# A 16x16 base inverse per head taken from VectorE to GpSimd by way of DRAM, and the value convolution put early in the turn

**Trace summary.** The page is one execution under the profiler, slowest core; times in us unless marked ns, Lnnn a source line. Parts: engine busy times, 40 slices in busy tenths (PEclk is TensorE's granted clock), DMA queues, the critical chain, the costliest instruction groups (busy, mean ns, idle before and its releaser), DMA issues. The chain is left out here.

```text
span 692.7 us, 9762 instructions; the slowest of 8 cores (685.2 to 692.7 us)
## 1 busy us (share of the span) xinstructions
PE 603.4 (87%) x3402; PEld 456.0 (66%) x3402; DVE 475.5 (69%) x1297; ACT 265.1 (38%) x648; POOL 171.8 (25%) x130
## 2 busy tenths in 40 slices
PE   1768199959977999999999999999999999999974
PEld 1433199847743678777877778878877887575531
DVE  1678879959423058678888888788788888875122
ACT  2635150413332266346444463463454525222110
POOL 0107459185001115224032141230230302001000
PEclk9989599989987999999999999999999999999998
DMA  8956000003345555103013031030020200739472
GB/s 259 327 176 187 0 1 0 1 4 57 107 116 183 156 182 152 62 1 121 32 51 103 1 92 62 1 123 31 7 86 1 101 22 1 215 120 273 155 234 100
DMA packets 23330, 67.65 MB, mean 98 GB/s; under 512 B 7409, under 2 KB 8241, under 8 KB 22258
## 3 DMA queue, kind: packets, MB, share of 16 engines
q1 hardware_dynamic: 22480, 65.93, 30.7%
q10 hardware_dynamic: 802, 1.10, 0.6%
HBM read 65.02 MB, written 0.56 MB: 95 GB/s over the span
## 5 line engine op out<-in xcount | busy, mean ns | idle before, releaser
L175 PE MATMUL ps<-hH,wH 128*128 128x512 f32 (+1 forms) x320 | 132.0, 412 | 1.6 <-PEq L1049 1.4
L177 PE MATMUL ps<-hH,wL 128*128 128x512 f32 (+1 forms) x320 | 118.6, 370 | 0.0
L176 PE MATMUL ps<-hL,wH 128*128 128x512 f32 (+1 forms) x320 | 118.2, 369 | 0.0
L170 POOL TENSOR_TENSOR wL<-raw,wH 128x1024 fp32r<-128x1024 f32 x27 | 64.5, 2388 | 162.4 <-ACT wH L165 162.3
L175 PEld LDWEIGHTS ps<-hH,wH 128*128 128x128 f32 x320 | 60.8, 190 | 10.9 <-issue 4.9
L177 PEld LDWEIGHTS ps<-hH,wL 128*128 128x128 f32 x320 | 60.3, 188 | 10.7
L1603 ACT ACTIVATE xs<-ps,cols 128x128 f32<-128x128 f32 x56 | 20.6, 368 | 118.5 <-PE ps L1456 118.4
L176 PEld LDWEIGHTS ps<-hL,wH 128*128 128x128 f32 x320 | 60.9, 190 | 4.3
L175 PE MATMUL ps<-wH,hH 128*128 128x512 f32 x64 | 26.9, 420 | 17.4 <-DVE p L844 17.4
L1781 DVE SCALAR_TENSOR_TENSOR kc<-cin_k,cw,kc 128x1024 f32<-128x1024 f32 x24 | 30.8, 1282 | 12.9 <-ACT kc L1536 12.4
L1729 POOL TENSOR_TENSOR dec<-dec,cst 128x128 f32<-128x128 f32 x8 | 3.6, 456 | 141.4 <-ACT dec L1581 141.4
(11 more groups left out here) (372 smaller groups left out, 1372.2 us busy)
## 6 DMA issues: line engine op xcount, KB each, us to landing
raw<-in_w_dram SPq DMA_DIRECT2D x63, 512.0 KB, 4.8
xr<-in_x_dram SPq DMA_DIRECT2D x8, 512.0 KB, 11.9
wada<-in_wada_dram SPq DMA_DIRECT2D x4, 1024.0 KB, 12.3
rg<-g_scratch SPq DMA_DIRECT2D x8, 512.0 KB, 6.8
gtan<-in_wgate_dram SPq DMA_DIRECT2D x8, 512.0 KB, 5.1
ada_low<-in_wada_dram SPq DMA_DIRECT2D x2, 1024.0 KB, 14.8
ada_high<-in_wada_dram SPq DMA_DIRECT2D x2, 1024.0 KB, 20.9
kc<-in_w_dram SPq DMA_DIRECT2D x4, 512.0 KB, 9.3
```

Of the source, the lines that this page charges most:

```text
L170: ins = eng.tensor_tensor(lo, raw_of(t), hi.bitcast(F32), ALU.subtract)
L175: pe.matmul(dst, lh, rh, start=first, stop=False)
L176: pe.matmul(dst, lh, rl, start=False, stop=False)
L177: return pe.matmul(dst, ll, rh, start=False, stop=last)
```

**Old kernel.**

| before | value |
|---|---|
| time, median of 3 | 696.98 us (695.47 to 697.61) |
| profiled execution, slowest core's span | 692.7 us (cores 685.2 to 692.7) |
| PE busy | 603.4 us (87%) |
| DVE busy | 475.5 us (69%) |
| ACT busy | 265.1 us (38%) |
| POOL busy | 171.8 us (25%) |
| granted TensorE clock, mean of each core | 0.957 to 0.968 |
| DMA | 23330 packets, 67.65 MB, mean 98 GB/s |

**Task.**

```python
def gated_delta_rule(q, k, v, g, beta):          # b=1, l=1024, h=8, dk=dv=128
    ...
    kk = jnp.einsum('nbhid,nbhjd->nbhij', kc, kc)
    tmat = jnp.eye(CHUNK) + jnp.where(strict, bc[..., :, None] * kk * decay, 0.0)
    u = triangular_solve(tmat, vc * bc[..., None], lower=True, unit_diagonal=True)
    w = triangular_solve(tmat, kc * (bc * jnp.exp(gc))[..., None], lower=True, unit_diagonal=True)
    ...
    def step(state, inp):
        v_new = u_i - jnp.einsum('bhcd,bhde->bhce', w_i, state)
        o = q_dec @ state + attn @ v_new
        state = state * g_last + k_dec^T @ v_new
```

**Patch.** Each head has 8 chunks of 8 blocks, so 64 systems of 16x16. N is written to an image in DRAM whole, and the 64 diagonal blocks are read back with one system on each of 64 partitions. GpSimd forms the inverses there by 28 short instructions and two copies. ScalarE makes the turned copy. Both results are written into two further DRAM images, zero off the blocks from the start, and these images are read back whole into Y and X. `blocks_system`, `blocks_inverse`, `substitution`, `spread` and `first_y` on VectorE are gone. The convolution taps of v go from the slots of levels 2 and 3 to slots 2, 6 and 8, its tanh to slot 9 and its SiLU to slot 11. ScalarE's split of the tiles (`split_hi`) goes from slots 5, 10 to 1, 11.

```diff
+NSYS = NT * P // SUB
+IMAGE_BLOCK = SUB * P + SUB
...
+        def image_rows(img):
+
+            return img.rearrange("(n x) -> n x", n=NT)[:, 0:P * P].rearrange("n (p f) -> p n f", f=P)
+
+        def image_blocks(img):
+
+            return img.rearrange("(s x) -> s x", s=NSYS)[:, 0:SUB * P].rearrange("s (r f) -> s r f", f=P)[:, :, 0:SUB]
...
+            V_TAPS, V_TANH, V_SILU = (2, 6, 8), 9, 11
...
+                    def store_system(h):
+                        for g in range(NQ):
+                            sp.wait_ge(a_free[g], a_no(h, ST_KK) + 1)
+                        if h:
+                            sp.wait_ge(S["n_moved"], 32 * h)
+                        sp.dma_start(image_rows(n_img), N_[:, :, :]).then_inc(S["n_moved"], 16)
+
+                    def load_system(h):
+                        sp.wait_ge(S["n_moved"], 32 * h + 16)
+                        if h:
+                            sp.wait_ge(S["inv_step"], INV_STEPS * h)
+                        sp.dma_start(sysN[:, :, :], image_blocks(n_img)).then_inc(S["n_moved"], 16)
+
+                    def store_inverse(h):
+
+                        sp.wait_ge(S["inv_step"], INV_STEPS * (h + 1))
+                        sp.wait_ge(S["y_moved"], 32 * h + 16)
+                        sp.dma_start(image_blocks(y_img), sysY[:, :, :]).then_inc(S["y_moved"], 16)
+                        sp.wait_ge(S["inv_turned"], h + 1)
+                        sp.wait_ge(S["x_moved"], 32 * h + 16)
+                        sp.dma_start(image_blocks(x_img), sysX[:, :, :]).then_inc(S["x_moved"], 16)
+
+                    def load_inverse(h):
+                        sp.wait_ge(S["y_moved"], 32 * h + 32)
+                        if h >= 2:
+                            sp.wait_ge(S["ap_full"], NT * (h - 1))
+                        sp.dma_start(Y[h % 2][:, :, :], image_rows(y_img)).then_inc(S["y_moved"], 16)
+                        sp.wait_ge(S["x_moved"], 32 * h + 32)
+                        if h:
+                            for g in range(NQ):
+                                sp.wait_ge(y_lev[g], (NL - 1) * h)
+                        sp.dma_start(X[:, :, :], image_rows(x_img)).then_inc(S["x_moved"], 16)
...
                             if l == 1:
-                                pe.wait_ge(y_first[g], h + 1)
+                                pe.wait_ge(S["y_moved"], 32 * h + 48)
...
-                            if l == 2:
-                                pe.wait_ge(x_done[g], 2 * h + 2)
+                            if l == 1:
+                                pe.wait_ge(S["x_moved"], 32 * h + 48)
+                            elif l == 2:
+                                pe.wait_ge(x_done[g], h + 1)
...
+                            if b < HEADS and s == 13:
+                                turned_inverse(b)
...
-                                if s in ((5, 10, 17) if t + 1 < HEADS else (5,)):
-                                    split_hi(act, (tile + 2, tile_of_turn(t + 1), tile_of_turn(t + 1) + 1)[(5, 10, 17).index(s)])
+                                if s in ((1, 11, 17) if t + 1 < HEADS else (1,)):
+                                    split_hi(act, (tile + 2, tile_of_turn(t + 1), tile_of_turn(t + 1) + 1)[(1, 11, 17).index(s)])
...
+                    def inverse(h):
+
+                        n0 = INV_STEPS * h
+                        if h:
+                            pool.wait_ge(S["y_moved"], 32 * h)
+                            pool.wait_ge(S["inv_turned"], h)
+                        pool.tensor_copy(sysY[:, :, :], eyeS[:, :, :]).then_inc(S["inv_step"], 1)
+                        pool.wait_ge(S["n_moved"], 32 * h + 32)
+                        pool.wait_ge(S["inv_step"], n0 + 1)
+                        pool.tensor_copy(sysY[:, 0, 1:SUB], sysN[:, 1:SUB, 0]).then_inc(S["inv_step"], 1)
+                        for j in range(1, SUB - 1):
+                            columns, rows = j + 1, SUB - 1 - j
+                            new = sysT[:, 0:columns * rows].rearrange("s (c r) -> s c r", r=rows)
+                            below = sysY[:, 0:columns, j + 1:SUB]
+                            pool.wait_ge(S["inv_step"], n0 + 2 * j)
+                            tt(new, sysY[:, 0:columns, j:j + 1].to_broadcast([NSYS, columns, rows]),
+                               sysN[:, j + 1:SUB, j].unsqueeze(1).to_broadcast([NSYS, columns, rows]), ALU.mult).then_inc(S["inv_step"], 1)
+                            pool.wait_ge(S["inv_step"], n0 + 2 * j + 1)
+                            tt(below, below, new, ALU.add).then_inc(S["inv_step"], 1)
...
                         elif t < HEADS:
                             own_offset(t)
                             split_lo(pool, tile + 2)
+                            if t == 1:
+                                pool.wait_ge(S["cw_in"], 32)
+                            inverse(b)
                             for n in range(2 if t + 1 < HEADS else 0):
                                 split_lo(pool, tile_of_turn(t + 1) + n)
...
-                                if s < SUB - 1:
-                                    substitution(b, s)
-                                elif s == SUB - 1:
-                                    for g in range(NQ):
-                                        spread(b, g)
-                                elif s == SUB:
-                                    for g in range(NQ):
-                                        first_y(b, g)
+                                if s in V_TAPS:
+                                    conv(b, "v", V_TAPS.index(s))
+                                elif s == V_SILU:
+                                    silu(b, "v")
...
-                            silu(b, "v")
-                            blocks_system(t)
```

More of the change, by code:

```diff
@@ L31 @@
 SHIFT, SCALE, GATE = range(3)
-IDENT, LE, GT_, ONES, JSWAP, BLOCKS, LEVEL0 = range(7)
-PAIR16 = LEVEL0 + 1
-NCONST = LEVEL0 + 2
+IDENT, LE, GT_, ONES, JSWAP, PAIR16 = range(6)
+NCONST = PAIR16 + 1
 C_NG, C_BETA, C_EG, C_ES, C_EGL, C_NB, C_HB = range(7)
@@ L92, with build_program @@
 AX = mybir.AxisListType.X
-def build_program(nc, a, out, g_dram):
+NSYS = NT * P // SUB
+IMAGE_BLOCK = SUB * P + SUB
+def build_program(nc, a, out, g_dram, images):
     ctx = ExitStack()
@@ L119, in build_program @@
         ident = cst[:, IDENT, :]
+        n_img, x_img, y_img = images
+        def image_rows(img):
+            return img.rearrange("(n x) -> n x", n=NT)[:, 0:P * P].rearrange("n (p f) -> p n f", f=P)
+        def image_blocks(img):
+            return img.rearrange("(s x) -> s x", s=NSYS)[:, 0:SUB * P].rearrange("s (r f) -> s r f", f=P)[:, :, 0:SUB]
         w_landed = [sem(f"w_landed{n}") for n in range(RL)]
@@ L1161, in build_program @@
             R = s5("R", [P, NT, P // 2])
-            eye16 = s5("eye16", [P, SUB])
+            eyeS, sysN, sysX, sysY = (s5(n, [NSYS, SUB, SUB]) for n in ("eyeS", "sysN", "sysX", "sysY"))
+            sysT = s5("sysT", [NSYS, SUB * SUB // 4])
             cw = s5("cw", [P, HEADS, 3 * CONV_K])
@@ L1176, in build_program @@
                                     flat(Y[0]), flat(kn[0]), kc[0][:, :]]
-            X16, N16 = R[:, :, 0:SUB], R[:, :, 2 * SUB:3 * SUB]
-            N32 = flat(mb)[:, 0:NT * 32].rearrange("p (n i) -> p n i", n=NT)
             even = flat(mb)[:, NT * 32:NT * 96].rearrange("p (n i) -> p n i", n=NT)
@@ L1188, in build_program @@
                      "s_done", "kq_full", "at_done", "o1_done", "o2_full", "o_done", "dt_act", "dt_done",
-                     "qsq_done", "half_full", "n16_done", "even_done", "sub_done", "so_done", "den_done", "ro_done", "on_done", "turned", "turned_out", "gate_w", "gate_acc")
+                     "qsq_done", "half_full", "even_done", "so_done", "den_done", "ro_done", "on_done", "turned", "turned_out", "gate_w", "gate_acc",
+                     "n_moved", "inv_step", "inv_turned", "x_moved", "y_moved")
             S = {n: sem("dn_" + n) for n in names}
@@ L1198, in build_program @@
             y_lev, y_done = [sem("y_lev0"), sem("y_lev1")], [sem("y_done0"), sem("y_done1")]
-            x_done, y_first = [sem("x_done0"), sem("x_done1")], [sem("y_first0"), sem("y_first1")]
+            x_done = [sem("x_done0"), sem("x_done1")]
             AB, LB, SB, CB = 2, 4, 6, 7
@@ L1236, in build_program @@
             KQ, O2, QQ = ps[:, SB, 0:P], ps[:, SB, P:2 * P], ps[:, SB, 2 * P:2 * P + 1]
-            row16 = lambda w: ps[:, SB, 3 * P:3 * P + NT * w].rearrange("p (n j) -> p n j", j=w)
             col = lambda h, c, n: cols[:, h, c, n:n + 1]
@@ L1240, in build_program @@
             UNITS_HEAD = 40
-            SUB_STEPS = 1 + 3 * (SUB - 1)
+            INV_STEPS = 2 * SUB - 2
             units_of = lambda t: (UNITS_HEAD if t < HEADS else 0) + KT * len(blocks_of_turn(t)) + (2 * (HEADS - 1) if t == TURNS - 1 else 0)
@@ L1316, in _ @@
                     sp.dma_start(cw[:, :, :], a["conv"]).then_inc(S["cw_in"], 16)
-                    sp.dma_start(eye16[:, :], a["eye16"]).then_inc(S["cw_in"], 16)
```

(79 more changed lines are left out.)

**Predicted.** PE set the pace; the new N-to-Y way (4.8 + 2.3 + 11 + 2.3 + 4.8, plus 2, about 27 us) makes turns 49.5 instead of 47.1 us, 19 us over eight turns: forecast 714 us, 8 in 10 between 687 and 748.

**After the run.** New time over old: 1.149, so slower.

The changed kernel takes 801.3 us (median; 800.2 to 819.3) where the kernel before takes 697.3 us beside it: a ratio of 1.149, 95% interval 1.146 to 1.153. The 819.3 us is an execution in which one die ran at a lower granted clock (0.83 to 0.85, the other die 0.89 to 0.90); the ratio leaves it out. The profiled execution's span is 799.2 us, before 692.7. The largest totals of the page fell or rose as the change would have them: VectorE from 475.5 to 382.1 us busy, GpSimd from 171.8 to 270.4.

What follows compares the result with a forecast made beforehand.

Steps and rivals of the forecast that it cites:

- PE set the pace before: In the head turns PE sets the pace; its largest waits are 6.9 us for vc and 2.3 us for Y.
- the 15 us of VectorE's work: DVE work removed from each 47.1 us turn, hardly on the path; removal returns little more than about 9 us.
- the serial way from N to Y: Through DRAM and GpSimd: about 27 us where N to Y had 24.1, so it becomes the loop setting the turn.
- The sum: Turn: 27 us N to Y plus 23 to the next N, less some 0.5, 49.5 instead of 47.1.
- Eight turns of 2.4 us: The longer turn, 49.5 instead of 47.1 us, counted over eight turns, makes 19 us.
- The solve: On GpSimd between blocks back and blocks out: 30 instructions at 0.37 us each, 11 us in all.
- all hand-overs and small pieces: On the way from N to Y: five hand-overs and the 64-byte pieces may add 2 us to 25.2.
- Y to the next N: Second part of a turn: 23 us as before, less some 0.5 that DVE no longer delays.
- The rival with Y in time and 688 us: Round trip 22 us, Y there before slot 17, PE's vc and Y waits go: about 688 us; faster by over 0.3%: 0.32.

**Why the prediction was wrong.**

The forecast was 714 us, slower, within 687 to 748; 801.3 was measured. The direction held, and so did the mechanism up to Y; what PE does behind Y did not. PE set the pace before; the 15 us of VectorE's work that the change takes from a turn stood beside the path; the serial way from N to Y became the loop that sets the turn. That loop is the main cause of the slowdown: with GpSimd's 28 short instructions left out, ScalarE's copy of their result put earlier and everything else of the change kept, a turn takes 46.3 us (before 46.9, changed 59.0), and the kernel 721.1 us beside 703.9 for the kernel before (ratio 1.023, changed 1.149). With half of them left out it took 761.0 us beside 696.3 (1.094). The sum had the turn at 49.5 us; it takes 57.2 in the turn looked at, 59.0 on average. (Eight turns of 2.4 us on 697 make 716, not the 714 of the forecast, which is nothing beside the miss.) These terms were wrong:

- **N to Y: about 27 us forecast, 30.6 measured (30.9 on the average of six turns).** The single transfers were well sized: N out 4.7 us (forecast 4.8), blocks in 2.8 (2.3), blocks out 2.5 (2.3), Y in 4.3 (4.8).
- **The solve: 11 us forecast, 13.4 measured.** Most of the 28 instructions do take 0.2 to 0.35 us, as estimated from GpSimd's rows for 8 and 128 elements. But three take 1.15 to 1.35 us. Each overlaps a 128x1024 step of VectorE's value convolution (two taps and the SiLU) and ends 0.1 to 0.2 us after it; one runs from 516.48 to 517.80 while VectorE's runs from 516.40 to 517.68. With the convolution put back late the solve takes 10.4 us, and the kernel 789.6 us beside 703.9 (ratio 1.120). The Trainium skill's page "SBUF — State Buffer", section "SBUF: two separate sides", says that an instruction of VectorE with two inputs in SBUF and a GpSimd instruction that reads SBUF take one port pair from each other as an exclusive lock, for a whole instruction. The trace agrees: the GpSimd instruction lasts as long as the other one, 1.32 us beside 1.28, instead of 0.27. So the two parts of the change work against each other.
- **GpSimd not free: in no term of its own, 3 us measured.** The blocks are in SBUF at about 512.5, the solve begins at 515.57. In between GpSimd splits a weight tile (3.3 us, begun at 510.82 when ScalarE had its half ready) and copies the identity (1.4 us). Two microseconds had been allowed for all hand-overs and small pieces together. In five of the six middle turns the solve begins 10.5 us behind N, whether N's store has landed 3.3 or 5.1 us behind it. So the sum had the wrong steps ahead of the solve: not the 7.1 us of the two transfers but GpSimd's own list set its start. A solve put ahead of the split was not tried.
- **Y to the next N: 23 less 0.5 forecast, 26.6 measured (28.1 on the average of six turns).** This is the step that failed in kind, and on the average the larger miss of the two halves of the turn. It took PE's pace from a trace in which PE hardly stops. With 8.1 us almost without work, PE's granted clock fell to about 0.55, and the first 7.8 us behind Y ran at it. Filling the wait with 58 useless matmuls a turn made the changed kernel faster, 790.1 us beside 703.9 (ratio 1.121 instead of 1.149), and in turns whose clock then stayed at 1.00 the stretch from the first step behind Y to N took 22.1 us; where it fell, 26.7.
- **The turns at the two ends: counted like the others, 34 us more than before in all.** Before the first N, 4.1 us pass more. The first turn has 19.2 us more: SyncE issues the store of N only 6.5 us behind N, behind loads of weight tiles in its list, and Y comes 35.3 us behind N. From the eighth N to its levels it is 10.9. There five of the 28 instructions are slow, and the solve takes 15.0 us; SyncE sits at the wait for it (until 699.6) ahead of the loads of the weight tiles, and PE then waits 7.7 us for one of those. These parts were read from the trace and not tried each by itself.

The rival with Y in time and 688 us needed a round trip of 22 us. Without the solve that state was reached in the middle turns, and they gained 0.6 us each, about half of what it names (9 us in eight turns).

**What to carry to other kernels.**

Work that is off the busy engine's path can come onto it when its latency grows: before moving a step to an idle engine, measure the window between its last input and its first reader, and add up the whole new way, with the wait until the new engine is free. A slack of nothing means that each microsecond is paid in every turn, and, if TensorE goes idle in it, paid again in part at a lower clock. GpSimd took no work for free here while VectorE had wide instructions with two operands in SBUF: look for short GpSimd instructions that take as long as VectorE's beside them.

**What the runs showed of the hardware.**

- The clock falls over a short wait, and the fall shows behind it. With half of the solve left out, PE waited 3.0 us for Y in the turn looked at; the clock was still 1.00 at the first step on Y, then 0.50 for about 10 us, and the 26.8 us from that step to N had a mean of 0.81. With the wait filled by useless matmuls, two middle turns in which PE still waited 1.7 and 1.8 us for Y took 26.7 us at 0.81; the four in which it waited 0 to 1.0 us took 22.1 us at 1.00.
- Blocks of 64 bytes cost little here: 64 KB in 1,024 such pieces landed in 2.5 to 2.8 us, 512 KB in pieces of 512 bytes in 4.0 to 5.2. The Trainium skill's page "DMA: Bandwidth & Descriptors", section "Anatomy of one DMA", fits a transfer issued by GpSimd as 2.0 us plus its bytes at 436 GB/s; the estimate by it would be 2.2 and 3.2 us. These transfers are issued by SP and took 0.3 to 2.0 us more; where the two differ, the rows decide.
- The wait between the two engines goes both ways, and the one that began first goes on. In the turn shown GpSimd's split of a tile began at 510.82, while VectorE's first tap of v ran (510.57 to 511.85), and took 3.29 us instead of 2.35. VectorE's accumulation for the gate row, which takes 1.28 us in the kernel before, began while that split ran (to 514.11) and took 2.97 us (512.21 to 515.18).
